# Order of x's loads, the first adaLN product and two heads' keys in an eight-core hybrid block

## The chip, the cores and the metric

The kernel runs as one program on all 8 cores of one Trainium2 chip. Each core computes the output of its own 128 of the 1024 tokens and for that loads x and all weights. The time is the device time in microseconds (us) of the slowest core.

The engines go by these names in the profile: PE is TensorE, which multiplies matrices (PEld is its weight load); DVE is VectorE; ACT is ScalarE; POOL is GpSimd; SP issues transfers. A q behind a name (SPq) is that engine's instruction queue.

## What is computed

One layer on x (1024 x 1024, float32). Cut to what matters here:

```python
mod = silu(c) @ ada_w + ada_b
sh1, sc1, g1, sh2, sc2, g2 = split(mod, 6)
h = rms_norm(x, norm1_w) * (1 + sc1) + sh1
z = h @ w_in                      # rq, rk, rv, rg, fq, fk, fv, ff, gr, gf
rq, rk = rotary(rq), rotary(rk) * 128 ** -0.5      # 4 heads of 128
ro = retention(rq, rk, rv)        # chunk-causal, decayed; then RMS norm per head
y_ret = silu(rg) * ro
y_fox = forgetting_attention(fq, fk, fv, log_sigmoid(ff + b_f))   # 8 heads
merged = sigmoid(gr) * (y_ret @ ret_proj) + sigmoid(gf) * (y_fox @ fox_proj)
x = x + g1 * (merged @ w_out)
h2 = rms_norm(x, norm2_w) * (1 + sc2) + sh2
x = x + g2 * ((silu(h2 @ w_gate) * (h2 @ w_up)) @ w_down)
return rms_norm(x, norm_f_w)
```

## The kernel before

Every product of float32 data is made of three matmuls. Each factor is split into a high part (a copy in the fp32r type, by ScalarE) and a low part (the value less the high part, by VectorE), and `three` multiplies high by high, high by low and low by high. Weights come in pieces of 1024 columns: SP loads a piece into a raw slot, ScalarE's `hi_part` and VectorE's `lo_piece` (the "split" steps of the lists) write one of five part slots, and TensorE waits for the low part.

A planner writes the order out by hand. `tensor_jobs` is TensorE's list. `Plan.steps` is the one list that ScalarE and VectorE both follow: splits, and "takes", which move a job's result out of PSUM. Results of most jobs go through a ring of four PSUM banks, in the order of the jobs; a job waits until the bank's former result was taken. `SPLITS_AROUND` says for some jobs how many splits stand ahead of and behind their takes. Takes of keys that come too early are held until the score before them.

The head of the kernel works like this. SP loads c, the identity, x in three groups of tokens (own x with the last) and then the first third of ada_w (columns for sh1 and sc1) in four quarters of columns, each as two transfers. ScalarE squares each x tile and sums it, VectorE scales the rows (L1048), TensorE turns them by transposes (L617), and ScalarE copies the turned units from PSUM to xnT (L882), feature by feature. Meanwhile VectorE (L1063, L1066) and GpSimd (L538, L550) multiply the quarters of ada_w by silu(c), five row blocks of eight on VectorE and three on GpSimd, and add them up over the row blocks. TensorE sums each quarter's two results over the partitions with ones (`mod_sum`, L630 and L631), VectorE adds the bias (`mod_finish`). Then each block of 128 features is modulated (ScalarE L902), its high part copied (L907) and its low part made (L1038), for all 1152 tokens (1024 and the core's own 128) at once.

Job ("rk0", 0) makes the keys of retention head 0 for both halves of tokens, block by block as these come, with the last two `mod_sum` calls between its blocks. Then come ("rq", 0), which is the queries of the own tokens for all heads, and ("rkA", 1) and ("rkB", 1), which are the keys of head 1 in two halves. ("turn_rq", 0) turns the rotated queries. ("rkA", 2) is the first half of head 2's keys, ("score", 0) the scores of head 0 into two further banks, ("rkB", 2) the second half of head 2's keys. A take of keys (L941 and on) swaps halves on ScalarE, multiplies by the rotary tables on VectorE (the first product from PSUM frees the bank), adds and splits into parts: two takes per head.

The second adaLN product (32 blocks of 512 KB on GpSimd's queue, VectorE's "ada2" steps, L1134 and L1137) is spread through the list, the first step right behind the take of ("rq", 0).

## Time and profile before

| what | us |
|---|---|
| time, median of 3 runs | 661.02 (652.79 to 668.39) |
| the profiled execution's own time | 655.15 |
| span of its slowest core (core 2), first to last instruction | 652.9 |
| spans of its eight cores | 629.9 to 652.9 |
| TensorE busy in the span | 577.9 |
| VectorE busy | 416.9 |
| ScalarE busy | 317.2 |
| GpSimd busy | 86.8 |

Times in the rows are microseconds from the span's start, in one profiled execution. Matmuls are pipelined, so their records overlap: the distance from start to start says more than the length of a record.

### The profile page before, as it was taken

To read this page: it belongs to the slowest core of one execution; us is meant where nothing else is said; L and a number is where in the kernel's file an instruction comes from. 1 tells how busy PE (TensorE), PEld (TensorE's weight loads), DVE (VectorE), ACT (ScalarE), POOL (GpSimd) and SP (SyncE) were. 2 spreads that over 40 slices of the span, in tenths; PEclk is the share of its full clock that TensorE was granted. 3 is DMA by queue.
4 is the path that set the end of the run, shared out by engine and by line. 5 is a ranking of instruction groups with operands and counts; after the bars stand their busy time and mean duration, and the time that the engine had idled before them with its cause. 6 is when DMAs were issued, how large, how long until landed. Compare 5 with 4: busy or idle time off the path is not lost.

```text
span 652.9 us, 7133 instructions; the slowest of 8 cores (629.9 to 652.9 us)
## 1 busy us (share of the span) xinstructions
PE 577.9 (89%) x2702; PEld 469.4 (72%) x2702; DVE 416.9 (64%) x484; ACT 317.2 (49%) x411; POOL 86.8 (13%) x97
## 2 busy tenths in 40 slices
PE   0738899998999889969999999999999679999975
PEld 0736677766887768835888888888888557887754
DVE  0578867787777756575546544143566588997884
ACT  3845534552434462323456423133564258776672
POOL 0299200000000001211110110002105000000000
PEclk9966799998999999989999999999999697999998
DMA  7997457579776974671655445016576999999990
GB/s 214 297 260 241 106 154 203 153 195 252 198 194 162 233 220 142 172 235 33 212 176 154 125 141 161 1 40 188 160 169 182 281 262 308 314 324 294 314 321 32
DMA packets 79825, 127.70 MB, mean 196 GB/s; under 512 B 6304, under 2 KB 37280, under 8 KB 79664
## 3 DMA queue, kind: packets, MB, share of 16 engines
q1 hardware_dynamic: 73488, 106.05, 55.7%
q0 software_dynamic: 5856, 21.04, 11.7%
q8 instruction: 21, 0.34, 0.2%
q10 hardware_dynamic: 448, 0.16, 0.1%
q14 instruction: 12, 0.10, 0.0%
HBM read 126.66 MB, written 0.57 MB: 195 GB/s over the span
## 4 chain that ended last, share of the span: by engine, by line
PE 40%; DMA 17%; DVE 8%; ACT 3%; issue 2%; DVEq 0%; SPq 0%; ACTq 0%
PE ps L598 13%; PE ps L600 12%; PE ps L599 12%; DMA b_ada<-in_ada_w 5%; DMA b_raw_tail<-in_w_up 5%; DMA b_raw_tail<-in_w_down 4%; DVE b_parts L1038 3%; DVE b_acc L1137 2%; DMA b_raw_tail<-in_w_gate 2%; ACT b_parts L894 2%; PE ps L693 2%; PE ps L777 2%; DMA b_raw<-in_w_in 1%; DVE b_yr L1221 0%; ACT b_sq_r L972 0%
## 5 line engine op out<-in xcount | busy, mean ns | idle before, releaser
L1038 DVE TENSOR_TENSOR b_parts<-b_raw,b_parts 128x1024 fp32r<-128x1024 f32 (+1 forms) x102 | 127.2, 1270 | 32.4 <-ACT b_parts L894 31.6
L894 ACT ACTIVATE b_parts<-b_raw 128x1024 fp32r<-128x1024 f32 (+1 forms) x102 | 103.4, 1037 | 60.6 <-DMA b_raw<-in_w_in 26.0
L598 PE MATMUL ps<-b_hT,b_parts 128*128 128x512 f32 (+1 forms) x208 | 84.8, 408 | 1.0 <-DVE b_parts L1038 1.0
L599 PE MATMUL ps<-b_hT,b_parts 128*128 128x512 f32 (+1 forms) x208 | 82.9, 399 | 0.0
L600 PE MATMUL ps<-b_hT,b_parts 128*128 128x512 f32 (+1 forms) x208 | 82.8, 398 | 0.0
L598 PE MATMUL ps<-b_parts,b_hT 128*128 128x512 f32 x200 | 78.8, 394 | 4.1 <-DVE b_parts L1038 4.0
L599 PE MATMUL ps<-b_parts,b_hT 128*128 128x512 f32 x200 | 77.9, 390 | 0.0
L600 PE MATMUL ps<-b_parts,b_hT 128*128 128x512 f32 x200 | 77.9, 389 | 0.0
L1038 DVE TENSOR_TENSOR b_parts<-b_raw_tail,b_parts 128x1024 fp32r<-128x1024 f32 x53 | 63.7, 1222 | 11.8 <-ACT b_parts L894 10.7
L894 ACT ACTIVATE b_parts<-b_raw_tail 128x1024 fp32r<-128x1024 f32 x53 | 55.1, 1057 | 18.5 <-DMA b_raw_tail<-in_w_up 7.1
L1137 DVE SCALAR_TENSOR_TENSOR b_acc<-b_ada,b_small,b_acc 128x1024 f32<-128x1024 f32 x28 | 35.7, 1280 | 19.3 <-DMA b_ada<-in_ada_w 19.3
L598 PEld LDWEIGHTS ps<-b_parts,b_hT 128*128 128x128 f32 x200 | 37.6, 188 | 13.5 <-DVE b_parts L1038 5.4
L598 PEld LDWEIGHTS ps<-b_hT,b_parts 128*128 128x128 f32 (+1 forms) x208 | 38.8, 186 | 10.9 <-DVE b_parts L1038 1.5
L600 PEld LDWEIGHTS ps<-b_hT,b_parts 128*128 128x128 f32 (+1 forms) x208 | 38.6, 186 | 10.5
L599 PEld LDWEIGHTS ps<-b_hT,b_parts 128*128 128x128 f32 (+1 forms) x208 | 38.8, 186 | 9.6
L555 POOL DMA_DIRECT2D b_ada<-in_ada_w x32 | 17.1, 536 | 197.9 <-DVE b_acc L1137 150.0
L600 PEld LDWEIGHTS ps<-b_parts,b_hT 128*128 128x128 f32 x200 | 37.5, 188 | 8.0
L599 PEld LDWEIGHTS ps<-b_parts,b_hT 128*128 128x128 f32 x200 | 37.6, 188 | 7.5
L575 POOL TENSOR_TENSOR b_raw<-b_raw,b_causal 128x1024 f32<-128x1024 f32 x8 | 19.2, 2395 | 168.6 <-DMA b_raw<-negf_rows 166.9
L598 PE MATMUL ps<-b_parts,b_h2T 128*128 128x512 f32 (+1 forms) x96 | 37.7, 393 | 1.1 <-DVE b_h2T L1038 0.7
L1038 DVE TENSOR_TENSOR b_kT<-ps,b_kT 128x512 fp32r<-128x512 f32 x16 | 11.0, 690 | 42.1 <-ACT b_kT L987 42.1
L987 ACT ACTIVATE b_kT<-ps 128x512 fp32r<-128x512 f32 x16 | 9.5, 596 | 57.0 <-PE ps L600 57.0
(216 smaller groups left out, 1142.0 us busy)
## 6 DMA issues: line engine op xcount, KB each, us to landing
b_raw<-in_w_in SPq DMA_DIRECT2D x56, 512.0 KB, 5.7
b_ada<-in_ada_w POOLq DMA_DIRECT2D x32, 512.0 KB, 6.1
b_raw_tail<-in_w_up SPq DMA_DIRECT2D x17, 512.0 KB, 14.4
b_ada<-in_ada_w SPq DMA_DIRECT2D x8, 1024.0 KB, 14.8
b_raw_tail<-in_w_gate SPq DMA_DIRECT2D x15, 512.0 KB, 15.9
b_raw_tail<-in_w_down SPq DMA_DIRECT2D x14, 512.0 KB, 14.0
b_raw_early<-in_w_in SPq DMA_DIRECT2D x8, 512.0 KB, 6.6
b_raw<-negf_rows SPq DMA_DIRECT2D x8, 512.0 KB, 6.9
```

What stands on the lines that cost most here:

```text
L555: pool.dma_start(ada2[:, i % 2, :], ada_w[0][k * P:(k + 1) * P, (2 + q) * D:(3 + q) * D]).then_inc(s_ada2[i % 2], 16)
L575: pool.tensor_tensor(raw_at(n), raw_at(n), causal[:, :], ALU.add).then_inc(masked, 1)
L598: pe.matmul(o, sh, mh, start=start, stop=False, **kw)
L599: pe.matmul(o, sh, ml, start=False, stop=False, **kw)
L600: return pe.matmul(o, sl, mh, start=False, stop=stop, **kw)
L693: last = pe.transpose(turn_bank(job, i)[:, b * P:(b + 1) * P], src[:, b * P:(b + 1) * P], ident[:, :])
L777: last = pe.matmul(ring_bank(job, q)[0:4, :], pick[:, i, :], acc2[:, c], start=(i == 0), stop=(i == 3))
L894: act.activation(parts[:, m % SPLIT, 0, 0:size], raw_at(n)[:, 0:size], ACT.Copy).then_inc(hi_made, 1)
L987: act.activation(dst, bank, ACT.Copy).then_inc(take_hi, 1)
L1038: return dve.tensor_tensor(o, value, f(hi), ALU.subtract)
L1137: dve.scalar_tensor_tensor(out=o, in0=a, scalar=cact[:, k:k + 1], in1=o, op0=ALU.mult, op1=ALU.add).then_inc(acc2_step, 1)
```

## The change

- x is loaded as (0, 2), (2, 4) tiles first, then the eight row blocks of ada_w's first third (each 128 rows by 2048 columns in one transfer) with the first two weight pieces between them, and then the other x tiles and own x. Normalising goes by groups of 4, 4 and 1 tiles.
- The whole first adaLN product is VectorE's: one step over 2048 columns for each row block, the last block in four quarters. GpSimd's part and its sums are dropped; `mod_sum` has one matmul for each 128 columns.
- A unit is now one block of 128 features for 512 tokens. TensorE turns it into one of four PSUM banks, and it is modulated straight from PSUM: even units by ScalarE, odd units by VectorE. Own tokens are turned and modulated behind the 16 units.
- ("rk0", 0) makes the keys of heads 0 and 1 together: for each unit three matmuls for head 0 and three for head 1, into four ring banks. Transposes of later units and the last `mod_sum` stand between them in TensorE's order. ("rkA", 1) and ("rkB", 1) are dropped from the list, and ("rkA", 2) stands ahead of ("turn_rq", 0).
- Splits 0 to 4 are written out in the head, and two splits stand ahead of the first take of ("rk0", 0).

The core of the diff:

```diff
+X_LOADS = [(0, 2), (2, 4), (4, 6), (6, 8), (8, 9)]
+X_GROUPS = [(0, 4), (4, 8), (8, 9)]
-ADA_DVE = 5
...
-    jobs = [("rk0", 0), ("rq", 0), ("rkA", 1), ("rkB", 1), ("turn_rq", 0), ("rkA", 2), ("score", 0),
+    jobs = [("rk0", 0), ("rq", 0), ("rkA", 2), ("turn_rq", 0), ("score", 0),
...
-RING_OUTS = {"rk0": 2,
+RING_OUTS = {"rk0": 4,
...
-SPLITS_AROUND = {("rk0", 0): (1, 0), ("rq", 0): (0, 2), ("rkB", 1): (0, 0), ("turn_rq", 0): (0, 3),
+SPLITS_AROUND = {("rk0", 0): (2, 0), ("rq", 0): (0, 2), ("turn_rq", 0): (0, 3),
...
+            load_x(0)
+            load_x(1)
+            for k in range(KT):
+                sp.dma_start(ada1[k][:, :, :], ada_w[0][k * P:(k + 1) * P, 0:2 * D].rearrange("p (i c) -> p i c", i=2)).then_inc(
+                    s_ada1[k], 16)
+                if k in (2, 4):
+                    load(k // 2 - 1)
+            for g in range(2, len(X_LOADS)):
+                load_x(g)
...
+            def first_keys(job, u):
+                q, k = u // KT, u % KT
+                pe.wait_ge(h_lo, u + 1)
+                if u == KT:
+                    pe.wait_ge(mod_made, QUARTERS)
+                for head in range(2):
+                    pe.wait_ge(*piece_ready(plan.first_piece[job] + head))
+                    wh, wl = part(plan.first_piece[job] + head)
+                    last = keys(ring_bank(job, 2 * head + q), wh, wl, k, q)
+                    if u == UNITS - 1:
+                        last.then_inc(ring_done, 2)
...
+            for u in range(4):
+                turn_unit(u)
+            pe.wait_ge(eps_made, 1)
+            mod_sum(0)
+            mod_sum(1)
+            mod_sum(2)
+            first = jobs[0]
+            for u in range(KT):
+                first_keys(first, u)
+                if u < 4:
+                    turn_unit(u + 4)
+                elif u >= 6:
+                    turn_unit(2 * u - 4)
+                    turn_unit(2 * u - 3)
+                if u == 0:
+                    mod_sum(3)
+            for u in range(KT, UNITS):
+                first_keys(first, u)
+                if u + 4 < UNITS:
+                    turn_unit(u + 4)
+                elif u + 4 < UNITS + 2:
+                    turn_own(u + 4 - UNITS)
...
+            for t in range(4):
+                square(t)
+            roots(0)
+            hi_part(0)
+            act.wait_ge(acc1_step, 1)
+            hi_part(1)
+            for u in range(4):
+                h_high(u)
+            square(4)
+            square(5)
+            h_high(4)
+            h_high(5)
+            square(6)
+            square(7)
+            roots(1)
+            h_high(6)
+            h_high(7)
+            square(TT)
+            roots(2)
+            for u in range(KT, UNITS):
+                h_high(u)
+                if u in (KT + 3, KT + 5, KT + 7):
+                    hi_part(u // 2 - 3)
...
+            normalise(0)
+            for k in range(KT - 1):
+                mod_step(k)
+                if k == 4:
+                    lo_piece(0)
+            lo_piece(1)
+            for q in range(3):
+                mod_step(KT - 1, q)
             mod_finish(0)
+            mod_step(KT - 1, 3)
+            h_value(1)
             h_low(0)
             mod_finish(1)
+            h_low(1)
...
+            h_value(7)
+            normalise(1)
+            h_low(6)
+            h_low(7)
+            normalise(2)
+            for u in range(KT, UNITS, 2):
+                h_value(u + 1)
+                h_low(u)
+                h_low(u + 1)
+                if u > KT:
+                    lo_piece(u // 2 - 3)
+            for i in range(2):
+                own_values(i)
```

## Rows read from the trace of the kernel before

**Rows 1.** The page's head.

```profile
span 652.9 us, 7133 instructions; the slowest of 8 cores (629.9 to 652.9 us)
```

**Rows 2.** Busy time of each engine by stretches: stretch, length, busy (instructions), granted clock, DMA.

```profile
core 2: us, PE busy (x) PEld busy (x) DVE busy (x) ACT busy (x) POOL busy (x), PEclk, DMA share, GB/s
...
40.00:71.80 31.80, 19.18 (x73) 16.67 (x74) 23.16 (x25) 15.76 (x13) 27.39 (x28) 0.61 0.63 195
71.80:106.46 34.66, 33.62 (x156) 27.82 (x156) 24.87 (x31) 16.59 (x20) 2.31 (x4) 0.95 0.68 178
106.46:140.00 33.54, 33.54 (x173) 25.71 (x173) 27.75 (x35) 18.67 (x27) 2.12 (x4) 1.00 0.56 152
...
300.00:500.00 200.00, 200.00 (x999) 168.50 (x998) 96.08 (x128) 86.56 (x116) 22.36 (x14) 1.00 0.47 133
500.00:652.90 152.90, 130.64 (x572) 104.75 (x570) 119.85 (x119) 95.39 (x112) 6.76 (x4) 0.91 0.88 270
```

**Rows 3.** Timeline of quarter 3: start, length, engine, line, tiles, count, idle before.

```profile
68.40 0.56 PE L630 MATMUL ps<-b_small,b_acc 128*128 128x1 f32 x2 [3.04 <-POOL b_acc1p L550]
...
71.80 0.77 PE L598 MATMUL ps<-b_hT,b_parts 128*128 128x512 f32 x1
```

**Rows 4.** Timeline of TensorE, the first matmul of ("rkA", 1).

```profile
86.88 0.50 PE L598 MATMUL ps<-b_hT,b_parts 128*128 128x512 f32 x1 [1.04 <-DVE b_parts L1038]
```

**Rows 5.** Timeline of TensorE: turn of rq, rkA of head 2, score 0, rkB.

```profile
97.90 0.60 PE L693 MATMUL ps<-b_ident,b_rq_m 128*128 128x128 f32 x4
...
98.58 0.39 PE L599 MATMUL ps<-b_hT,b_parts 128*128 128x512 f32 x1
...
103.83 0.22 PE L598 MATMUL ps<-b_rqT,b_rkT 128*128 128x128 f32 x1
...
106.46 0.45 PE L598 MATMUL ps<-b_hT,b_parts 128*128 128x512 f32 x1
```

**Rows 6.** Timeline of ScalarE and VectorE: the first waits for x and ada_w.

```profile
13.20 1.06 ACT L870 ACTIVATE b_sq<-b_xt 128x1024 f32<-128x1024 f32 x1 [7.52 <-DMA b_xt<-in_x]
...
38.04 0.48 DVE L1063 TENSOR_SCALAR b_acc<-b_ada,b_small 128x512 f32<-128x512 f32 x1 [0.35 <-DMA b_ada<-in_ada_w]
```

**Rows 7.** DMA summary of 10 to 18 us, and of 24 to 54 us.

```profile
DMA packets 787, 2.72 MB, mean 340 GB/s; under 512 B 48, under 2 KB 148, under 8 KB 787
...
DMA packets 8753, 8.58 MB, mean 286 GB/s; under 512 B 147, under 2 KB 8476, under 8 KB 8752
```

**Rows 8.** Busy time by stretches as in rows 2; DMA at the right.

```profile
12.00:16.00 4.00, 0.00 (x0) 0.00 (x0) 0.00 (x0) 2.80 (x5) 0.00 (x0) 1.00 1.04 355
...
36.00:40.00 4.00, 2.06 (x10) 2.09 (x10) 3.55 (x5) 0.04 (x1) 3.84 (x5) 0.69 0.89 234
```

**Rows 9.** Groups by line and shape: busy us, mean ns of one; idle before.

```profile
L1137 DVE SCALAR_TENSOR_TENSOR b_acc<-b_ada,b_small,b_acc 128x1024 f32<-128x1024 f32 x28 | 35.7, 1280 | 19.3 <-DMA b_ada<-in_ada_w 19.3
L1066 DVE SCALAR_TENSOR_TENSOR b_acc<-b_ada,b_small,b_acc 128x512 f32<-128x512 f32 x16 | 16.7, 1042 | 0.6
L1048 DVE TENSOR_SCALAR b_xt<-b_xt,b_small 128x1024 f32<-128x1024 f32 x9 | 6.6, 789 | 0.1
L1038 DVE TENSOR_TENSOR b_parts<-b_raw_early,b_parts 128x1024 fp32r<-128x1024 f32 x9 | 11.0, 1222 | 2.7 <-ACT b_parts L894 2.7
L1038 DVE TENSOR_TENSOR b_rkT<-b_rk_m,b_rkT 128x512 fp32r<-128x512 f32 x8 | 5.5, 692 | 5.6 <-ACT b_rkT L944 5.6
L1035 DVE TENSOR_TENSOR b_rk_m<-ps,b_rope 128x512 f32<-128x512 f32 x8 | 5.5, 689 | 1.4 <-ACT b_rk_sw L942 1.3
L894 ACT ACTIVATE b_parts<-b_raw_early 128x1024 fp32r<-128x1024 f32 x9 | 9.4, 1049 | 4.8 <-issue 3.3 <-DMA b_raw_early<-in_w_in 1.2 <-PE ps L600 0.3
L941 ACT ACTIVATE b_rk_sw<-ps 64x512 f32<-64x512 f32 x8 | 4.8, 596 | 6.5 <-PE ps L600 6.3
```

**Rows 10.** Timeline of TensorE in the first keys, at its two clocks.

```profile
52.22 0.63 PE L599 MATMUL ps<-b_hT,b_parts 128*128 128x512 f32 x1
52.64 0.63 PE L600 MATMUL ps<-b_hT,b_parts 128*128 128x512 f32 x1
...
74.94 0.46 PE L599 MATMUL ps<-b_hT,b_parts 128*128 128x512 f32 x1
```

284 lines of the change are left out of this document (139 added, 145 removed).

## The prediction

> **What bounds the kernel now.** I read first the page's head and the profiled execution's own time: a span of 652.9 us [rows 1] in an execution of 655.15 us, so 2.25 us lie around the span; the median of the runs shown is 661.02 us, 5.9 us above that execution. All sums below are made in the trace's time and carried over to the median as a difference. Differences under 2% (13 us) can hardly be told from no change here.
>
> Next I read the busy time by stretches [rows 2]. TensorE is the bound from 71.8 us to 500 us: 33.6 of 34.7 us, then 33.5 of 33.5, and 200 of 200 from 300 on. The last stretch has the DMA engines at 88%. The head of the kernel is the weak part: TensorE is busy 19.2 of 31.8 us between 40 and 71.8, at a mean granted clock of 0.61, while GpSimd is busy 27.4. The timeline there [rows 3] shows the cause: the sums of quarter 3 start at 68.40 after TensorE waited 3.04 us for GpSimd's last product, and the matmuls that follow start at 71.80. So GpSimd's share of the adaLN product sets when the keys can finish. From 86.88 us, after a gap of 1.04 [rows 4], to 140 us TensorE doesn't stand at all.
>
> Everything after the head is paced by buffers coming free and by TensorE's order, so a shift of the head moves the rest by as much. I therefore compare one point: the start of the first matmul after score 0, job ("rkB", 2). Both kernels have then done the same products (keys of heads 0 and 1, rq, first half of head 2, its turn, score 0). Before it stands at 106.46, with score 0 starting at 103.83 [rows 5].
>
> **When the first adaLN product is done (T).** The change removes 40 GpSimd instructions and the 16 sums of their results on TensorE, and the vector engine does all eight row blocks as they land. The last block ends the wait, so T is its landing. Ahead of it in SP's queue lie four x tiles (2.10 MB), eight blocks of 1.05 MB and two key pieces of 0.52 MB, 11.53 MB in all; x tiles 4 to 8 and own x (2.62 MB) are moved behind it. Before, the first 1.57 MB had landed at 13.20 and 8.91 MB (x, own x, two quarters) at 38.04 [rows 6]. The rates differ by packet [rows 7]: 340 GB/s where x's 4 KB rows prevail, 286 GB/s where quarters of 1 KB rows do. The new blocks are rows of 8 KB, nearest to x: 8.91 MB after the first 1.57 take 26.2 us at 340. The key pieces have rows of 512 bytes; a stretch that held one moved 234 GB/s [rows 8], so 1.05 MB take 4.6 us. T = 13.2 + 26.2 + 4.6 = 44.0 us. Bounds: all at 355 GB/s, the best stretch [rows 8], gives 41.3; all at 286 gives 48.0.
>
> The Trainium skill, "DMA: Bandwidth & Descriptors", section "Specifications", says that transfers of 512 bytes or more run at line rate; by that, rows longer than the 1 KB of before gain nothing, and the sum would have T = 48 instead of 44. The trace speaks against it (286 beside 340 GB/s, [rows 7]), but the two stretches also differ in what else was running.
>
> VectorE keeps up: a step over 2048 columns is estimated at 2.35 us from 1.28 us for 1024 [rows 9], against 3.1 us between landings.
>
> **From T to the first key matmul.** Block 6 lands 3.1 us ahead of T; its step (2.35) and the second key piece's low part (1.22) behind it end at T + 0.5. The last block is done in quarters of 0.7 us; the same 512 columns took 1.04 beside GpSimd [rows 9], which is idle now. TensorE's sums start at T + 1.3. Eight matmuls took 3.4 us at half clock (68.40 to 71.80 [rows 3]); four take 1.7, so three sums end at T + 6.4. Beside them VectorE makes shift and scale (0.6), the last quarter (0.7) and a value from PSUM (0.7), ScalarE makes value and high part (0.6 each), VectorE the low part (0.7): unit 0 is ready at T + 5.9. So keys start at T + 6.4 = 50.4. That is not earlier than the first keys of before (three of them run by 52.64 [rows 10]), but now they need not stop for quarters.
>
> **The lockstep.** TensorE has 96 key matmuls of 0.228 us (98.58 to 103.83 for 23 of them [rows 5]), 21.9, and now also 14 turns of four transposes between them; before, they ran while it had nothing else to do. One turn holds the queue about 0.45 us (97.90 to 98.58 with one matmul inside [rows 5]): 6.3. After the long wait the clock stands at 1.2 GHz, as before, where a matmul took 0.42 (52.22 to 52.64) and the keys begun at 71.80 came to full speed at 74.94 [rows 3, 10]: seven matmuls at 0.2 more, 1.5. The fourth sum: 1.3. Last, unit 6 waits: normalising x tiles 4 to 7 stands on VectorE ahead of its low part, 0.2 + 4 x 0.73 [rows 9] after four squares of 1.06 [rows 6] on ScalarE: TensorE stands 1.8 us. Sum 32.8: keys of both heads end at T + 39.2. Here VectorE needs about 2.1 us for a pair of units and 3.3 with a weight split, TensorE 3.6, so in the second half TensorE sets the pace; x tiles 4 to 7 land at 50.2, before they are asked for at about 52.6, and own x at 51.7. Were that cover gone, its delay would go to the sum.
>
> **After the lockstep, where it is given back.** The ring has four banks and the keys of two heads fill all four; rq needs bank 0. Before, rq and the next key half found banks free. Bank 0 comes free only after: own values and their parts (VectorE until T + 40.3), two weight splits that stand ahead of it (ScalarE 1.05 each), two swaps (0.6 each) and the first product from PSUM (0.69; all [rows 9]). That is T + 43.5: TensorE stands 4.3 us. Then rq 5.45, half a key 5.45, turn 0.36 (T + 54.8); the turned rq's parts 1.5; score 0 starts at T + 56.3, where before rkA of head 2 covered the parts. Score 0 takes 2.63 [rows 5]. ("rkB", 2) needs bank 2, which head 1's first half holds until VectorE has worked through a split, an adaLN step, a split, the score product (1.22, as a split of 1024 columns) and the first product of head 1: T + 61.4. Adding 0.6 for a half clock after the 4.3 us gap (0 to 1.7): T + 62.0.
>
> T + 62.0 = 106.0, against 106.46. Of the roughly 9 us by which the two heads' keys are earlier, 4.3 go to bank 0, 1.5 to the parts of rq and 2.5 to bank 2. Behind that point the lists are the same in both kernels and I expect the same pace: score 1 finds head 1 turned (T + 70.2, while ("ff", 0) ends at T + 73). The difference is -0.5 us: 654.7 for the profiled execution, 660.5 against the median; I say 660.
>
> GpSimd's loads of the second adaLN product start some 17 us earlier as they wait for the last sum alone; but VectorE takes them at the same places of its list, so this saves nothing by itself. SP's loads of the next pieces also start earlier; the wait that this takes away is the gap at 86.88 [rows 4], which the comparison already contains.
>
> **Rivals.**
> (a) Faster: the loads run at 355 GB/s (-2.7) and ScalarE's squares run early enough that unit 6 doesn't wait (-1.8), without a clock loss (-0.6): about -5.5 us, 655 on the median. For it: there is such a stretch [rows 8]. Against: the 512-byte pieces.
> (b) Slower: the transfer of the blocks stays at 286 GB/s although its rows are longer; T = 48 and every later step moves with it: +3.5, 664. The place is SP's queue between 15 and 48 us; it decides from the rate at which the new order loses its lead, T = 44.5, or 335 GB/s for the long rows. It is the case that the rule of the Trainium skill quoted above would make; by the two rates of [rows 7] I hold it for the less likely one.
> (c) Slower: the clock. Between 40 and 71.8 us keys in bursts with pauses got 0.61 [rows 2]. If the units' handing over between TensorE, ScalarE and VectorE leaves pauses like those, the lockstep's first half stays at 1.2 GHz: 42 more matmuls at 0.2 us and 7 turns at 0.4: +11, 671. It decides from pauses in units 1 to 5 like the one of 3.04 us ahead of 68.40, after which the sums ran at half clock [rows 3]; I find none there, since at 1.2 GHz TensorE would be the slowest of the three engines and so be busy.
> (d) The gaps after the lockstep don't come about since the first bank is freed at once: -8, 652. It would need the takes to stand ahead of the splits, and they don't.
>
> **How the numbers follow.** Forecast (within 3 us of 660) 0.40; (a) 0.2; (b) 0.2; (c) 0.12; (d) 0.08. The bounds of T are 41.3 and 48, those of the gaps -1 and +3 and the runs' medians move by some us of themselves: 650 takes in (a) and nearly (d), 669 takes in (b) and half of (c). Faster by over 2% (below 648) needs (a) and (d) together: 0.08. Slower by over 2% (above 674) needs (b) and (c) together: 0.06. Within 2%: 0.86.
>
> **What would show it.** The last block's step on VectorE near 45 us; first key matmul near 50; both heads' keys ended near 83; a TensorE gap of about 4 us ahead of rq that VectorE's product from PSUM ends, one of 1.5 ahead of score 0 and one of 2 to 3 behind it; the next matmul near 106; GpSimd without tensor work before the causal masks. Wrong if T is off by more than 3 us, if units wait for each other in the lockstep, if a shift at 106 us isn't found again at 300 us, or if the gaps behind the lockstep are other than these.

## The result, and the profile after

The changed kernel took 664.67 us (median of 5 runs, 662.87 to 699.24) beside 659.09 us (median of 5, 652.79 to 668.39) for the kernel before: a ratio of 1.013, with an interval of 1.0072 to 1.0188. It is slower by some 1.3%. I had forecast no change, -0.5 us. One of the five runs of the changed kernel was a disturbed one and is left out of the ratio.

Two later comparisons on other chips gave 1.0005 (0.9975 to 1.0035) and 1.0034 (0.9977 to 1.0092). So the loss isn't a fixed 1.3% of this kernel. On both of these chips the kernel before ran at a mean granted clock of 0.91, against 0.95 in its first profile, and the changed kernel beside it at 0.95 to 0.96 (more under "What stays open"). What the traces below show alike in all of them is that the head of the changed kernel comes later than forecast.

The page of the changed kernel begins with this line, as [rows 1] of the kernel before. The profiled execution took 669.74 us.

```profile
span 667.7 us, 7075 instructions; the slowest of 8 cores (640.8 to 667.7 us)
```

Busy time by stretches on its slowest core, columns and stretches as in [rows 2] (the last stretch ends with the span):

```profile
core 4: us, PE busy (x) PEld busy (x) DVE busy (x) ACT busy (x) POOL busy (x), PEclk, DMA share, GB/s
40.00:71.80 31.80, 15.83 (x63) 14.11 (x63) 15.10 (x24) 9.31 (x15) 1.20 (x2) 1.00 0.73 249
71.80:106.46 34.66, 28.41 (x140) 23.01 (x139) 28.69 (x41) 21.93 (x35) 0.00 (x0) 0.95 0.32 96
106.46:140.00 33.54, 29.93 (x148) 22.74 (x148) 22.21 (x30) 12.68 (x18) 2.11 (x4) 0.90 0.47 143
300.00:500.00 200.00, 193.63 (x934) 157.69 (x935) 100.58 (x129) 81.01 (x107) 19.93 (x13) 0.98 0.45 133
```

Between 40 and 140 us TensorE is busy 12.2 us less than before (74.2 against 86.3 us: 3.4, 5.2 and 3.6 less in the three stretches). GpSimd's 27.39 us are gone, as planned, and TensorE stands all the same.

The timeline of TensorE on that core shows where (start, length, engine, line, tiles, count, idle before; the rows that answer to [rows 3 to 5]):

```profile
55.97 5.25 PE L647 MATMUL ps<-b_small,b_acc 128*128 128x1 f32 x24 [31.98 <-DVE b_acc L1121]
61.09 0.77 PE L609 MATMUL ps<-b_hT,b_parts 128*128 128x512 f32 x1
...
68.48 0.63 PE L611 MATMUL ps<-b_hT,b_parts 128*128 128x512 f32 x1
...
70.47 0.40 PE L611 MATMUL ps<-b_hT,b_parts 128*128 128x512 f32 x1
...
78.20 0.50 PE L609 MATMUL ps<-b_hT,b_parts 128*128 128x512 f32 x1 [1.60 <-DVE b_hT L1098]
...
101.36 0.77 PE L609 MATMUL ps<-b_parts,b_hT 128*128 128x512 f32 x1 [4.65 <-issue]
...
113.77 0.60 PE L729 MATMUL ps<-b_ident,b_rq_m 128*128 128x128 f32 x4
115.77 0.33 PE L609 MATMUL ps<-b_rqT,b_rkT 128*128 128x128 f32 x1 [1.41 <-DVE b_rqT L1098]
...
121.31 0.77 PE L609 MATMUL ps<-b_hT,b_parts 128*128 128x512 f32 x1 [2.20 <-DVE b_rk_m L1095]
...
124.86 0.41 PE L611 MATMUL ps<-b_hT,b_parts 128*128 128x512 f32 x1
```

The four waits that the forecast named are there, each within 0.4 us of its size: unit 6 (1.60, forecast 1.8), rq (4.65, forecast 4.3), rq's parts (1.41, forecast 1.5), bank 2 (2.20, forecast 2.5). What isn't as forecast is the start, 61.09 instead of 50.4, and the pace behind each wait: starts 0.43 us apart, the pace of 1.2 GHz, until about 70 us, and again behind 101.36 and 121.31.

The core shown is the latest of eight. The means of the eight cores are the fairer measure, and all figures without a core's number below are such means. "Landed" is the start of the last block's issue plus the time to its landing that its line gives.

| us | forecast | before | changed | changed, e8_same | changed, e14_again |
|---|---|---|---|---|---|
| last block landed (T) | 44.0 | | 49.6 | 47.7 | 47.7 |
| first key | 50.4 | | 55.9 | 54.3 | 54.3 |
| both heads' keys ended | 83.2 | | 90.6 | 89.5 | 88.5 |
| rq | 87.5 | | 95.2 | 94.1 | 93.2 |
| score 0 | 100.3 | 101.6 | 110.1 | 108.9 | 108.2 |
| ("rkB", 2) | 106.0 | 104.2 | 115.4 | 114.4 | 113.7 |

(Before, rq stood behind the keys of head 0 alone, so its place is not comparable.) The last row is the point that the forecast compared: 9.4 us late, 5.6 of it already at T, 1.8 in the lockstep and 2.1 between rq and score 0. The forecast set it against 106.46, which is core 2 of the kernel before; the mean of that kernel's cores is 104.2, so against the kernel before the point has moved by 11.2 us.

Why T is late begins in SP's queue. Its timeline on core 4 (an issue's length is how long SP was held by it):

```profile
1.65 0.94 SPq L519 DMA_DIRECT2D b_xt<-in_x  x2
2.63 2.78 SPq L542 DMA_DIRECT2D b_ada<-in_ada_w  x3
5.45 0.52 SPq L537 DMA_DIRECT2D b_raw<-in_w_in  x1
6.02 14.95 SPq L542 DMA_DIRECT2D b_ada<-in_ada_w  x2
21.01 1.89 SPq L537 DMA_DIRECT2D b_raw<-in_w_in  x1
22.95 11.00 SPq L542 DMA_DIRECT2D b_ada<-in_ada_w  x3
33.99 3.61 SPq L519 DMA_DIRECT2D b_xt<-in_x  x2
```

Behind each key piece (1024 rows of 512 bytes) the issue of a block holds SP: 14.07 of the 14.95 us are one issue, the second behind the first piece, and 9.81 of the 11.00 us are the first behind the second piece. The last block's row, a single issue, says when it was issued and how long it took to land, 33.5 + 20.7 = 54.2 us:

```profile
L542 SPq DMA_DIRECT2D b_ada<-in_ada_w x1: 432/432/432, 33.5 to 33.5; - x1
...
DMA to landing us min/median/max: 20.7/20.7/20.7
```

VectorE's timeline (the rows that answer to the second of [rows 6]) shows the landings in bunches instead of one every 3.1 us: it waits 7.63 us and then has two blocks at once, and 8.65 us ahead of the last three:

```profile
33.94 4.81 DVE L1121 SCALAR_TENSOR_TENSOR b_acc<-b_ada,b_small,b_acc 128x2048 f32<-128x2048 f32 x2 [7.63 <-DMA b_ada<-in_ada_w]
38.67 1.22 DVE L1098 TENSOR_TENSOR b_parts<-b_raw,b_parts 128x1024 fp32r<-128x1024 f32 x1
48.53 2.35 DVE L1121 SCALAR_TENSOR_TENSOR b_acc<-b_ada,b_small,b_acc 128x2048 f32<-128x2048 f32 x1 [8.65 <-DMA b_ada<-in_ada_w]
51.68 2.35 DVE L1121 SCALAR_TENSOR_TENSOR b_acc<-b_ada,b_small,b_acc 128x2048 f32<-128x2048 f32 x1 [0.80 <-DMA b_ada<-in_ada_w]
53.95 1.22 DVE L1098 TENSOR_TENSOR b_parts<-b_raw,b_parts 128x1024 fp32r<-128x1024 f32 x1
55.08 2.07 DVE L1121 SCALAR_TENSOR_TENSOR b_acc<-b_ada,b_small,b_acc 128x512 f32<-128x512 f32 x3
```

Its step of 2048 columns takes 2.35 us and the quarter of 512 takes 0.69, as estimated (1.04 beside GpSimd in [rows 9]).

### The profile page after: what moved, and what is told of

Read it like the earlier page. It is cut to its first block, busy times and chain, and to the rows that moved or that the text cites. A ratio compares the mean times of both kernels' runs of the same rounds, so it can differ in the third digit from the quotient of the medians.

```text
span 667.7 us, 7075 instructions; the slowest of 8 cores (640.8 to 667.7 us)
## 1 busy us (share of the span) xinstructions
PE 567.1 (85%) x2670; PEld 458.8 (69%) x2670; DVE 420.2 (63%) x496; ACT 306.1 (46%) x404; POOL 48.1 (7%) x57
## 3 DMA queue, kind: packets, MB, share of 16 engines
q0 software_dynamic: 5856, 21.04, 10.7%
## 4 chain that ended last, share of the span: by engine, by line
PE 35%; DMA 17%; DVE 7%; issue 4%; ACT 3%; SPq 1%; DVEq 0%; ACTq 0%
PE ps L609 11%; PE ps L611 11%; PE ps L610 11%; DMA b_ada<-in_ada_w 4%; DMA b_raw_tail<-in_w_out 4%; DMA b_raw_tail<-in_w_gate 3%; ACT b_parts L926 2%; DMA b_raw_tail<-in_w_up 2%; DVE b_parts L1098 2%; DVE b_acc L1234 2%; DMA b_raw<-in_w_down 2%; DMA b_raw_tail<-in_w_down 2%; PE ps L729 1%; SPq L537 1%; PE ps L815 1%
## 5 line engine op out<-in xcount | busy, mean ns | idle before, releaser
L1098 DVE TENSOR_TENSOR b_parts<-b_raw,b_parts 128x1024 fp32r<-128x1024 f32 (+1 forms) x102 | 126.7, 1264 | 33.5 <-ACT b_parts L926 33.1
L1098 DVE TENSOR_TENSOR b_parts<-b_raw_tail,b_parts 128x1024 fp32r<-128x1024 f32 x53 | 63.5, 1222 | 14.1 <-ACT b_parts L926 13.2
L609 PEld LDWEIGHTS ps<-b_hT,b_parts 128*128 128x128 f32 (+1 forms) x208 | 38.6, 186 | 13.5 <-issue 2.4
L611 PEld LDWEIGHTS ps<-b_hT,b_parts 128*128 128x128 f32 (+1 forms) x208 | 38.5, 185 | 10.5
L609 PE MATMUL ps<-b_parts,b_h2T 128*128 128x512 f32 (+1 forms) x96 | 38.2, 398 | 1.8 <-DVE b_parts L1098 1.1
L610 PE MATMUL ps<-b_parts,b_h2T 128*128 128x512 f32 (+1 forms) x96 | 36.9, 384 | 0.0
L611 PE MATMUL ps<-b_parts,b_h2T 128*128 128x512 f32 (+1 forms) x96 | 36.7, 382 | 0.0
```

The lines of the kernel that those rows point to most:

```text
L609: pe.matmul(o, sh, mh, start=start, stop=False, **kw)
L610: pe.matmul(o, sh, ml, start=False, stop=False, **kw)
L611: return pe.matmul(o, sl, mh, start=False, stop=stop, **kw)
L1098: return dve.tensor_tensor(o, value, f(hi), ALU.subtract)
```

## The experiments

They ran on four chips, called A to D here; a ratio is always against the kernel before on the same chip. Times are medians.

**First round (chip A): the gaps, the product, the second head, the rows.**

Two unit banks are idle after the lockstep. This run gives them to rq and to the second half of head 2's keys, so that these wait for no bank of the ring:

```diff
+SPARE = {("rq", 0): 4, ("rkB", 2): 7}
...
         def ring_bank(job, i=0):
+            if job in SPARE:
+                return ps[:, SPARE[job], :]
...
-                ring_wait(plan.ring[job])
+                if job not in SPARE:
+                    ring_wait(plan.ring[job])
```

> The changed kernel, but the result of rq goes to PSUM bank 4 and that of the second half of head 2's keys to bank 7 (both idle then), so neither waits for a ring bank. Theory A (what the changed kernel gains in the keys is given back at the two bank waits and at the low clock behind them): the gap of 4.65 us ahead of rq shrinks to under 2, the one of 2.20 behind score 0 to under 0.3, matmuls behind them run at full speed, and the time falls by 7 to 11 us against the changed kernel: ratio to before 0.997 to 1.003. Rival B (VectorE's queue behind the lockstep is the bound, the banks only show it): the gaps move to score 0 and score 1, under 3 us gained, ratio 1.008 or more.

667.10 us beside 669.02, ratio 1.0008 (0.9947 to 1.007). On core 0 the gap ahead of rq is 1.39 us (own values' parts end it), a new one of 1.62 stands ahead of the first half of head 2's keys, which now waits for the ring in rq's place, 1.41 is left ahead of score 0, and none behind it:

```profile
87.90 0.50 PE L612 MATMUL ps<-b_parts,b_hT 128*128 128x512 f32 x1 [1.39 <-DVE b_hT L1103]
95.25 0.47 PE L612 MATMUL ps<-b_hT,b_parts 128*128 128x512 f32 x1 [1.62 <-DVE b_rk_m L1100]
102.81 0.33 PE L612 MATMUL ps<-b_rqT,b_rkT 128*128 128x128 f32 x1 [1.41 <-DVE b_rqT L1103]
```

From the first key to ("rkB", 2) it takes 54.9 us (53.8 to 108.7) instead of 59.4, so the two banks cost the change 4.5 us there. The gaps shrink as theory A has it, but one of them moves and the gain is 4.5 us instead of 7 to 11.

The first adaLN product on VectorE alone, in the kernel before:

```diff
-ADA_DVE = 5
+ADA_DVE = 8
...
-                    pe.matmul(o, acc1[:, q, i, c], ones, start=True, stop=False)
-                    last = pe.matmul(o, acc1p[:, q, i, c], ones, start=False, stop=True)
+                    last = pe.matmul(o, acc1[:, q, i, c], ones, start=True, stop=True)
```

> The kernel before with one part of the change alone: all eight row blocks of each quarter of the first adaLN product on VectorE, nothing of it on GpSimd, eight sums fewer on TensorE per two quarters; loads, lockstep and job list as before. Theory A (GpSimd's share is what holds the head of before, and VectorE is fast enough once GpSimd doesn't work beside it: 0.7 us a step of 512 columns): the sums of quarter 3 start at 61 to 64 instead of 68.4, 5 to 8 us faster than before, ratio 0.988 to 0.993. Rival B (VectorE stays at 1.04 us a step and eight steps a quarter make it the bound): quarter 3 at 68 or later, ratio 1.000 or more.

662.17 us, ratio 0.9963 (0.9905 to 1.002). The sums of quarter 3, at 68.40 in [rows 3], start at 64.22 on core 4, and VectorE ends their wait:

```profile
64.22 1.02 PE L611 MATMUL ps<-b_small,b_acc 128*128 128x1 f32 x8 [1.84 <-DVE b_acc L1046]
```

In the mean of the cores they start at 63.9 instead of 67.9, and score 0 comes 3.4 us earlier (98.2). VectorE's step of 512 columns takes 0.75 us on core 4, where it took 1.04 beside GpSimd ([rows 9]). GpSimd did hold the head of the kernel before, by 3 to 4 us, as theory A has it. The 5 to 8 us that it expected of the total aren't shown: the interval of the ratio includes 1.

The changed kernel with head 0 alone in the lockstep and head 1's keys behind rq, as before:

```diff
-    jobs = [("rk0", 0), ("rq", 0), ("rkA", 2), ("turn_rq", 0), ("score", 0),
+    jobs = [("rk0", 0), ("rq", 0), ("rkA", 1), ("rkB", 1), ("turn_rq", 0), ("rkA", 2), ("score", 0),
...
-                for head in range(2):
+                for head in range(1):
```

> The changed kernel with one part undone: only head 0's keys run in the lockstep; head 1's halves stand behind rq as in the kernel before. Loads, adaLN product and units as changed. Theory A (two heads fill the ring and rq must wait for bank 0): no gap ahead of rq beyond 1 us, none behind score 0, the matmul after score 0 starts 6 to 10 us earlier relative to the first key matmul than in the changed kernel (60.2 us there on the slowest core), ratio to before 1.000 to 1.005. Rival B (the second head's matmuls fill time in which TensorE would stand between units): the keys of one head take as long as those of two within 3 us, 11 us of matmuls come behind them, and the kernel is slower than the changed one.

670.19 us, ratio 1.0131 (1.0004 to 1.0259). One head's lockstep takes 29.2 us (52.2 to 81.4), two heads' 34.6. With one head TensorE waits for units, 3.15 us at unit 6 on core 6, and 4.56 us ahead of rq just the same:

```profile
67.45 0.50 PE L609 MATMUL ps<-b_hT,b_parts 128*128 128x512 f32 x1 [3.15 <-DVE b_hT L1098]
...
87.54 0.80 PE L609 MATMUL ps<-b_parts,b_hT 128*128 128x512 f32 x1 [4.56 <-DVE b_hT L1098]
```

Here own values' parts end that wait (VectorE's line 1098), not a bank. So the bank is only the later of two causes that lie 3.3 us apart (e1_banks: 1.39 left). The second head isn't what costs: its 48 matmuls, 10.9 us of work, lengthen the lockstep by 5.4. With one head it takes 62.2 us from the first key to ("rkB", 2) instead of 59.4. So theory A failed, and so did rival B's 3 us for the two lockstep lengths.

Rows of 1 KB instead of 8 KB for the blocks (two transfers each; the product's tiles follow by quarters):

```diff
-                sp.dma_start(ada1[k][:, :, :], ada_w[0][k * P:(k + 1) * P, 0:2 * D].rearrange("p (i c) -> p i c", i=2)).then_inc(
-                    s_ada1[k], 16)
+                for i in range(2):
+                    sp.dma_start(ada1[k][:, :, i, :], ada_w[0][k * P:(k + 1) * P, i * D:(i + 1) * D].rearrange(
+                        "p (q c) -> p q c", c=QW)).then_inc(s_ada1[k], 16)
```

> The changed kernel with the same order of loads, but each row block of the adaLN weights arrives in rows of 1 KB (two transfers each) instead of 8 KB. The last block's first quarter step on VectorE starts at 45.5 to 55.1 us on the eight cores of the changed kernel, 49.9 on average. Theory A (the transfers of eight cores at once set the rate, row length above 512 bytes doesn't): average within 2 us of 49.9. Rival B (the prediction's: 1 KB rows are slower, 286 beside 340 GB/s): average later by about 4 us, near 54.

Two runs, 679.99 and 673.27 us, too few for a ratio. T is 46.6, where the long rows of e1_banks on the same chip have 47.4. So T isn't late because of the length of the blocks' rows. But the edit also spreads SP's issues (none lasts over 3.9 us, and x follows at 37.5 instead of 31.3 us), and 12.4 MB have moved by T instead of 13.5: 281 GB/s from 2.5 us on against 301, with the DMA engines busy 0.96 of that time in both.

The rule of the Trainium skill that the prediction quoted ("DMA: Bandwidth & Descriptors", section "Specifications": line rate from 512 bytes on) has rows of 1 KB and 8 KB move alike. These two rates differ by 7%, nearer to that than the 286 and 340 GB/s of the forecast, and the spread of the issues may have its part in them.

**Second round (chip B): the place of the key pieces, and the clock.**

> The changed kernel once more, beside the kernel before and the three variants that follow, so that all five stand on one chip. Theory A (what the change gives away lies ahead of the matmul after score 0): slower than the kernel before by 1.0 to 1.8%, first quarter of the last block's step at 48 to 50 us (mean of the cores), first key 6 us behind it, score 0 at 108 to 111 us, and about 4 us longer from score 0 to the last score than in the kernel before. Theory B (the difference came from the chip that the first runs fell on): within 0.5% of the kernel before.

661.88 us beside 661.94: 1.0005, theory B by its time, theory A by its trace (T 47.7, score 0 at 108.9, 49.4 us from score 0 to the last matmul of the last score against 44.4). Both hold a part; the two kernels' profiles on one chip were still missing.

```diff
                 sp.dma_start(ada1[k][:, :, :], ...)
-                if k in (2, 4):
-                    load(k // 2 - 1)
+            for n in range(2):
+                load(n)
             for g in range(2, len(X_LOADS)):
                 load_x(g)
```

(ScalarE's and VectorE's splits of the two pieces move behind the first units.)

> The changed kernel with the two key pieces (rows of 512 bytes, 1.05 MB together) loaded behind the eight row blocks rather than behind the third and the fifth; their splits move behind the first units. Theory A1 (every byte ahead of the last block costs the same, about 290 GB/s): the last block's first quarter 3.6 us earlier than in the changed kernel. Theory A2 (rows of 512 bytes cost more, 213 to 234 GB/s as in the stretches that held one): 4.5 to 4.9 us earlier. In both the pieces then land 2 to 5 us behind the last block, so the first key waits for the first of them and score 0 comes only 1 to 3 us earlier; total 1 to 3 us less. Theory B (the load order isn't what makes the last block late): no difference in the first quarter's start.

656.78 us, ratio 0.9913 (0.9882 to 0.9945). T is 37.5, 10.2 us earlier, more than twice what any theory had. On core 4 SP issues all eight blocks by 8 us, and is then held 24.17 us by the two key pieces, so that x tiles 4 to 7 are not issued before 32.23:

```profile
2.63 5.35 SPq L542 DMA_DIRECT2D b_ada<-in_ada_w  x8
8.02 24.17 SPq L537 DMA_DIRECT2D b_raw<-in_w_in  x2
32.23 6.02 SPq L519 DMA_DIRECT2D b_xt<-in_x  x2
```

The run moves two things at once: the key pieces, and x. The third and fourth rounds tell them apart. The first key waits for its piece and comes at 45.2; ("rkB", 2) is 7.1 us earlier than in e8_same, the total 5.1.

```diff
             pe.wait_ge(eps_made, 1)
+            for step, n in ((5, 24), (6, 24), (7, 8)):
+                pe.wait_ge(acc1_step, step)
+                for b in range(n):
+                    pe.transpose(ps[:, 0, b % 4 * P:(b % 4 + 1) * P], xt[:, 0, 0:P], ident[:, :])
             mod_sum(0)
```

> The changed kernel with 56 transposes whose result nobody reads, on TensorE while it waits for the adaLN product: 24 behind the fifth block's step, 24 behind the sixth's, 8 behind the seventh's. Theory A (TensorE runs at half clock for about 9 us after its wait, because it stood still, and that is part of what the change loses): the 24 matmuls of the first three sums take 2.6 rather than 5.25 us, the keys behind them run at 0.23 rather than 0.43 us each from the start; the units' hand-over then bounds the first ones, so the two heads' keys end 3 to 6 us earlier and the total falls by 3 to 6 us. Theory B (the low clock doesn't come from standing still, or the lockstep is bound by ScalarE and VectorE anyway): sums and first keys as before or shorter, but the keys' end moves by less than 1 us.

661.60 us, 0.9992 (0.9954 to 1.0029). The three sums take 2.9 (2.74 to 3.39 by core) instead of 5.25 us, as theory A has it, but the lockstep ends only 1.7 us earlier behind T (40.1 against 41.8 us in e8_same), and the total doesn't move: nearer to theory B.

e7_all joins these two edits and the spare banks, without new code.

> The changed kernel with the three together: key pieces behind the blocks, the transposes that keep TensorE going, and the two spare banks of the run e1_banks (rq and the second half of head 2's keys don't wait for a ring bank). Theory A: the gains add, since each lies at another place of one chain: 1 to 3, 3 to 6 and 7 to 8 us, so 11 to 16 us less than the changed kernel and 3 to 8 us (0.5 to 1.2%) less than the kernel before. Theory B (a later stage paces the kernel, so that an earlier score 0 is given back): no more than the spare banks alone gave, that is level with the kernel before.

649.82 us, 0.9824 (0.9767 to 0.9881): 12.1 us less than e8_same beside it, and ("rkB", 2) at 100.8, 13.6 us earlier: theory A, as far as the changed kernel goes.

**Third round (chip C): what delays T, and the kernel before once more.**

> The kernel before, with a profile of its own beside the other kernels, since in e8_same the two kernels took the same time although the matmul behind score 0 stands 10 us later in the changed kernel's trace (114.4, mean of the cores) than in the first trace of the kernel before (104.2). Theory A (the first trace of the kernel before, of an execution of 655 us, shows a lucky one): here that matmul stands at 107 us or later, or the stages behind it are longer by 4 us or more than in that trace, and its time is near 661. Theory B (the head is as in the first trace, and the changed kernel wins its 10 us back behind it): 104 again, and 7 to 10 us less in the changed kernel between there and the end; the ratio of this run against the kernel before is 1 in both.

654.85 us, 1.0003 against the same kernel's other runs. ("rkB", 2) at 105.4 (104.2 in the first trace): the head is as it was, theory B's first half. From there to the end of the span it takes 542.1 us (539.5 in the first trace), and 536.8 to 538.9 in the three traces of the changed kernel: 0.6 to 5.3 us are won back, where theory B's second half wants 7 to 10. The head isn't the place to look for the difference between the chips.

The next run reads the two key pieces as rows of 4 KB (other weights than those two heads'):

```diff
                 if kind == "piece":
                     src = piece_source(pieces[j])
+                    if n < 2:
+                        src, dst = w_in[0][n * P:(n + 1) * P, 0:D], dst[:, 0:D]
```

> The changed kernel whose first two key pieces are read as 128 rows of 4 KB each from the projection matrix, the same 0.52 MB apiece at the same places of SP's queue; these are other weights than the two heads' keys, so that this part of the computation is wrong. Theory A (the pieces' 1024 rows of 512 bytes hold up what is issued behind them: SP stood 13 to 15 us at the issue behind the first of them): all eight blocks are issued by 9 us, the last block's sums start near 41 us instead of 49, and score 0 comes about 8 us earlier than in e8_same. Theory B (any 1.05 MB at that place of the queue does the same): the sums start at 48 to 50 us again.

661.57 us, 1.0102 (1.0045 to 1.016). SP has issued all blocks by 14 us, and T is 45.3: 2.4 us earlier than in e8_same, not 8. The sums start at 46.4, between the two theories. Busy time by stretches on core 4, this run first and e4_keys_late second (DMA's rate is the last column):

```profile
20.00:26.00 6.00, 3.11 (x15) 2.70 (x13) 5.21 (x3) 0.36 (x1) 0.00 (x0) 1.00 0.96 268
26.00:32.00 6.00, 0.00 (x0) 0.00 (x0) 2.45 (x2) 0.70 (x1) 0.00 (x0) 0.56 0.98 344
32.00:38.00 6.00, 0.00 (x0) 0.00 (x0) 3.76 (x3) 1.06 (x1) 0.00 (x0) 0.50 1.02 296
```

```profile
20.00:26.00 6.00, 1.68 (x10) 1.44 (x8) 5.15 (x3) 0.00 (x0) 0.00 (x0) 0.89 1.00 343
26.00:32.00 6.00, 0.00 (x0) 0.00 (x0) 4.52 (x3) 0.00 (x0) 0.00 (x0) 0.50 1.02 347
```

Even as rows of 4 KB, the key pieces come with stretches of 268 and 296 GB/s; the changed kernel has 261 there.

e11_late_banks is e4_keys_late with the spare banks, without new code.

> The changed kernel with the key pieces behind the blocks and the two spare banks, without the transposes that keep TensorE going. Theory A (the gain of e7_all comes from these two; the transposes gave nothing, since the keys wait for their piece in it): within 1.5 us of e7_all, that is a ratio of 0.980 to 0.986. Theory B (the transposes gave their 2.5 us of sums and the full clock behind them): 3 us or more slower than e7_all, a ratio of 0.987 or above.

656.42 us, 0.9993 (0.9959 to 1.0027), on this chip beside a kernel before of 655.93; ("rkB", 2) at 102.8. By its number that is theory B; whether the transposes or the chip make the difference to e7_all, e18_all_again shows below.

```diff
-                if k in (2, 4):
-                    load(k // 2 - 1)
...
         def _(pool):
+            for n in range(2):
+                piece = pieces[loads[n][1]]
+                src = piece_source(piece)
+                dst = raw_at(n)[:, 0:piece_size(piece)].rearrange("p (a b) -> p a b", a=KT)
+                pool.dma_start(dst[:, 0:4, :], src[:, 0:4, :]).then_inc(s_key[n], 16)
+                pool.dma_start(dst[:, 4:KT, :], src[:, 4:KT, :]).then_inc(s_key[n], 16)
```

> The changed kernel whose two key pieces, in their rows of 512 bytes, are issued at the start by GpSimd's queue (each in two halves) instead of by SP between the blocks. Theory A (the loss is the hold on SP's issue, not the time that such rows take on the DMA engines): SP issues all eight blocks by 9 us and the sums start at 41 to 43 us. Theory A2 (the rows themselves take the DMA engines' time, wherever they are issued): SP isn't held, but the sums start at 46 us or later. In both no wait for a key piece is left behind the sums, and by A score 0 comes 6 to 8 us earlier than in e8_same.

661.76 us, 1.0113 (1.0061 to 1.0166). SP isn't held (blocks issued by 12 us); T is 45.9, sums at 47.5: theory A2's number. But with long rows T was 45.3 (e10_long_keys), so the short rows' own time on the DMA engines makes some 0.6 us of it. Neither the hold alone nor the rows alone is the cause.

**Fourth round (chip D, and C again): what lies behind in the queue.**

```diff
+            sp.wait_ge(s_ada1[6], 16)
             for g in range(2, len(X_LOADS)):
                 load_x(g)
```

> The changed kernel in which SP waits for the seventh row block to have landed before it issues x tiles 4 to 8 and own x (2.62 MB); everything else in its place. Theory C (SP's queue isn't worked off in its order: transfers issued behind the blocks share the DMA engines with them, and 2 to 3 MB of x have moved before the last block is there): the last block's sums start at 42 to 44 us instead of 49, as the forecast had them, score 0 comes 4 to 6 us earlier than in the changed kernel, and unit 6 waits 2 to 4 us longer, since x lands later. Theory A (rows of 512 bytes ahead of the last blocks cost the time): the sums start at 47 us or later.

665.11 us, 0.9948 (0.9876 to 1.002). T is 46.3, 1.4 us earlier than in e14_again beside it, but the blocks behind the held issue still land in a bunch, and sums start at 48.2: theory A's number. The share of x that theory C names is there, but as 1.4 us at T and 1.0 at the sums instead of 5 to 7. By T 11.9 MB have moved instead of e14_again's 13.5.

> The changed kernel once more, for a fourth comparison with the kernel before (1.013 at first, 1.0005 in e8_same) and as the base of the three others on this chip. Theory A (its loss of about 10 us at the matmul behind score 0 is worth 0 to 1.3% at the end, by the chip): a ratio between 1.000 and 1.015, sums at 48 to 50 us.

664.82 us, 1.0034 (0.9977 to 1.0092), sums at 49.1, as expected.

e15_held_banks joins the wait of e13_x_held, the key pieces on GpSimd's queue and the spare banks, without new code.

> The changed kernel with three edits: SP holds x tiles 4 to 8 and own x back until the seventh block has landed, GpSimd's queue issues the two key pieces at the start (as in e12_pool_keys), and rq and the second half of head 2's keys take the spare banks 4 and 7. Theory C: sums at 41 to 43 us, first key 5 us behind them without a wait for its piece, no gap of 4 us ahead of rq, score 0 at 97 to 99 us; 8 to 12 us faster than the changed kernel on this chip and faster than the kernel before. Theory A: sums at 47 us, as in e12_pool_keys, and no more than the spare banks' 1.2%.

654.20 us, 0.9886 (0.9809 to 0.9962), 10.6 us less than e14_again, as theory C has it. T is 44.1. The sums start at 45.9 and score 0 at 101.3, 2 to 3 us behind theory C's places.

e16_held_warm adds the 56 unread transposes.

> The kernel of e15_held_banks and the 56 unread transposes on TensorE ahead of the sums. Theory A (the half clock behind TensorE's long wait costs about 4 us, and can be had back now that no key piece is late): sums in 2.7 rather than 5.25 us, the two heads' keys ended 3 us or more earlier behind the sums' start, 2 to 4 us faster than e15_held_banks. Theory B (as e6_warm showed, ScalarE's and VectorE's hand-over of the first units takes what the sums give): within 1 us of it.

655.65 us, 0.9894 (0.981 to 0.9979): theory B. TensorE's timeline on core 0, without the transposes first (e15_held_banks), then with them:

```profile
45.50 5.25 PE L658 MATMUL ps<-b_small,b_acc 128*128 128x1 f32 x24 [20.82 <-DVE b_acc L1134]
50.62 0.77 PE L620 MATMUL ps<-b_hT,b_parts 128*128 128x512 f32 x1
```

```profile
46.60 2.74 PE L658 MATMUL ps<-b_small,b_acc 128*128 128x1 f32 x24
50.34 0.80 PE L620 MATMUL ps<-b_hT,b_parts 128*128 128x512 f32 x1 [0.99 <-DVE b_hT L1115]
...
52.64 0.63 PE L622 MATMUL ps<-b_hT,b_parts 128*128 128x512 f32 x1
...
54.65 0.48 PE L620 MATMUL ps<-b_hT,b_parts 128*128 128x512 f32 x1
```

The sums are fast, then TensorE waits 0.99 us for the first unit, and the keys fall back to 0.43 us each up to 54.65. The wait alone doesn't decide it: in e6_warm four cores run the first unit's keys 0.23 us apart behind a wait of 0.99 to 1.01 us (one of the four up to the fifth key), a fifth core runs them 0.43 us apart behind 1.01 us, and in this run core 1 does so without a wait. The end of the lockstep comes 1.0 us earlier behind the sums' start (38.0 against 39.0 us).

e17_long_held joins the wait of e13_x_held and the key pieces in rows of 4 KB.

> The changed kernel with both edits that bear on the last block's landing: the two key pieces read as rows of 4 KB (as in e10_long_keys: other weights, so that this part of the computation is wrong) and x tiles 4 to 8 and own x held back until the seventh block has landed. The last block landed at 47.7 us in e8_same and e14_again, at 45.3 with long key rows alone, at 46.3 with x held alone, at 37.5 with the keys behind the blocks. Theory C (both what comes behind and the rows of 512 bytes cost time; the rate of e4_keys_late, 10.5 MB by 37.5 us, holds for long rows): 11.5 MB are there by 40.5 to 41.5 us. Theory D (11.5 MB take until 44 us whatever their rows, as in e15_held_banks): 43.5 to 45 us.

661.03 us, 1.0069 (1.0033 to 1.0104). T is 44.1: theory D.

> The kernel of e7_all once more on another chip, since there the kernel before was slow (662 us) and e11_late_banks, the same without the unread transposes, only drew level with the kernel before on a third chip. Theory A (key pieces behind the blocks, spare banks and a TensorE kept going are worth 9 to 12 us to the kernel before): a ratio of 0.980 to 0.988. Theory B (it was the chip): 0.992 or above.

655.99 us, 1.0003 (0.9969 to 1.0036): theory B. On chip C e7_all's version is no faster than the kernel before, and with 655.99 beside e11_late_banks' 656.42 us the transposes give nothing there.

## Why the prediction was wrong

**T: the step that failed.** The prediction said "Ahead of it in SP's queue lie four x tiles (2.10 MB), eight blocks of 1.05 MB and two key pieces of 0.52 MB, 11.53 MB in all; x tiles 4 to 8 and own x (2.62 MB) are moved behind it". It gave what stands behind the last block no time, and SP's issuing none either. Where SP isn't held and x really waits, 11.53 MB are there at 44.1 us (e15_held_banks, e17_long_held), and 44.0 was forecast. The rest is what was left out. The bytes of x tiles issued behind the blocks move beside the blocks': +1.2 us (45.3 in e10_long_keys, the same with x not held) to +1.8 (45.9 in e12_pool_keys). And the key pieces' rows of 512 bytes hold SP, so that the last three blocks are issued at 23 us or later (core 4) and land in a bunch: +2.2 us (46.3 in e13_x_held). Both together make 47.5 to 48.1 by these sums; 47.7 was measured twice, 49.6 in the first profile. By T 13.7 MB have moved in the first profile and 13.5 in the other two (mean of the cores), 11.9 where x is held.

That the 44.0 itself came out is luck: two errors cancel. Without the key pieces ahead of it the last block is there at 37.5 us (e4_keys_late) to 38.5 (e11_late_banks), where the sum has 13.2 + 26.2 = 39.4. The two pieces then add 5.6 to 6.6 us instead of 4.6, in rows of 4 KB as well (e17_long_held). (1.05 MB at the 234 GB/s quoted are 4.5 us, not 4.6.)

The Trainium skill, "DMA: Bandwidth & Descriptors", section "Queues, rings and completion order", says that a transfer is spread over up to 16 rings and that completion isn't first in, first out for one issuing engine. In the traces of the changed kernel SP's transfers of the first 60 us land in the order of their issue on every core; only in e3_rows_1k do five land 0.1 to 0.9 us ahead of a key piece issued before them. What the forecast missed is another thing: a transfer that lands later has by then moved part of its bytes. Up to the last landing at 54.2 us core 4 had moved 14.7 MB (the 36 slices of its DMA rate up to 54 us summed, 1.5 us each), with 11.53 ahead in the queue.

Rival (b), the same wait sized by 286 GB/s (T = 48.0, 664), had the time nearly right by the wrong cause. The blocks' long rows do move at the forecast's rate where no key piece comes with them (343 and 347 GB/s in e4_keys_late), and T was late for other reasons. I gave it 0.2, and my choice between the rates stood on two stretches that differed in what else ran, as the prediction itself said.

**From T to the first key.** Forecast 6.4 us, measured 6.4 (49.6 to 55.9), and 6.6 in e8_same.

**The lockstep.** Forecast 32.8 us, measured 34.6, and 35.2 in e8_same. Unit 6's wait was right (1.60). The clock's term was too small: 13 key matmuls, two turns and the fourth sums run at the pace of 1.2 GHz on core 4 (61.09 to 70.2), where I had 7 matmuls. By core it is 6 to 13 of them: the three cores with 6 take 33.1 to 33.5 us for the lockstep, the other five 35.1 to 35.7. That it stayed half clocked for the first half, rival (c), didn't come about. Of TensorE's low pace little can be had back: with the sums at full pace the lockstep ends only 0.8 us (e16_held_warm) and 1.7 us (e6_warm) earlier behind T, and no total became shorter; in e16_held_warm TensorE then waits for VectorE's first unit.

**The gaps.** All three were there with their causes' sizes: 4.65, 1.41 and 2.20 us on core 4. (The terms written down for bank 0 add up to T + 44.3; the T + 43.5 comes with VectorE's two low parts of 1.22 us in place of ScalarE's splits and swaps, and on core 4 they are what VectorE works through ahead of the product.) Rival (d) had the order of the list wrong, as argued. The first has two causes close together: e1_banks took the bank's away and 1.39 us of own values' parts were left.

**The clock behind the gaps.** Forecast 0.6 us; from rq to score 0 it took 14.9 instead of 12.8. On core 4 the first seven matmuls of rq run at half pace, and those behind ("rkB", 2) until 124.86.

**Behind 106 us.** "I expect the same pace" failed in both directions: the mean of the cores is 8.5 us late at score 0 (110.1 against 101.6), 11.2 at ("rkB", 2), 13.4 at the last matmul of the last score (159.3, 145.9), 10.8 at the second adaLN's sums (296.9, 286.1) and 10.7 at the last matmul (647.0, 636.3). That the 11.2 us are nearly all found again at 300 us, as the prediction wanted, comes of a loss and a recovery that cancel. What is lost up to the last score is the low clock behind the gaps and one more gap (0.89 us at 162.45 on core 4); the recovery lies between the mix products and the second adaLN's sums (69.9 us from the last of the one to the first of the other against 72.4), where TensorE stands 4.2 us ahead of those sums instead of 5.9. For it I have argued no more than that GpSimd's loads start earlier. The prediction called TensorE the bound from 71.8 to 500 us, but [rows 2] leave out 140 to 300 us, and there TensorE of the kernel before is busy 145.5 of 160 us on core 2.

**What stays open.** The medians differ by 5.6 us, the two profiled executions by 14.6 and the cores' mean spans by 10.6; the kernel before was profiled in an execution of 655.15 us, below its median, and the changed kernel in one of 669.74 us, above it.

That the ratio is 1.013 at first and 1.0005 and 1.0034 on B and D goes with the clock of the kernel before. Over the runs that enter the ratios, the mean granted clock of its cores is 0.906 on B and 0.908 on D, and that of the changed kernel beside it 0.961 and 0.954. In the first profile of the kernel before it is 0.951, and on C 0.949. Its cores span 650.9 and 650.5 us in the mean on B and D, and 645.3 on C. So on B and D the changed kernel draws level with a kernel before that is some 5 us slower than on C. Why its clock is lower there no run shows, and the changed kernel itself didn't run on C.

On C three versions of the changed kernel whose ("rkB", 2) is 4.7 to 5.9 us behind e9_before's 105.4 are 0.7 to 1.1% slower (e10_long_keys, e12_pool_keys, e17_long_held), and the two in which it is 2.6 and 1.5 us earlier are level (e11_late_banks, e18_all_again). Beside the changed kernel itself, cures of T and of the ring gained on both chips where they ran together: 0.982 (e7_all to e8_same, 649.82 to 661.88) and 0.984 (e15_held_banks to e14_again). That they beat the kernel before is shown on B and D, where its clock is lower, and not on C. Also open is why stretches with a key piece on SP's queue move some 260 to 300 GB/s whatever its rows are.

## What to carry to other kernels

When a wait hangs on the landing of a transfer, count the bytes that will have moved by then, also of what stands behind it in the queue; what isn't needed yet has to be held back by a wait, since in these traces a later place in the queue didn't do it. Look at the length of each DMA issue in the queue's own timeline: here a transfer of 1024 short rows held the queue for what stood behind it, so it goes last or on another queue. Price the clock behind every new wait of TensorE from a stretch of the trace behind a wait of that length, not with a token half microsecond. And before two ratios from different chips are set side by side, compare the granted clocks of the kernel that both are measured against.

## What the runs showed of the hardware that I had not expected

- One issue on SP's queue lasted 14.07 us, the second behind a transfer of 1024 rows of 512 bytes, and two such transfers held SP for 24.17 us; with rows of 4 KB in their place SP issued on.
- In the stretch of 40 to 71.8 us the granted clock of core 4 is recorded as 1.00, while its keys ran 0.43 us apart, the pace of 1.2 GHz, until 70.2. The matmuls' own starts had to be read.
- Transposes ahead of them (9.2 us on core 0 of e16_held_warm) kept the one-column sums at full pace (2.74 against 5.25 us for 24), but the 512-column keys behind the sums ran at half pace at first on all eight cores of that run and on four of e6_warm, with and without a wait between.
- The same kernel before had a mean granted clock of 0.949 on one chip and of 0.903 to 0.908 on three others, over the runs that enter the ratios.
